# Interleaving the RMSNorm/transpose stage with the first pass of the gated-convolution stage, and loading the GLA weights one stage earlier

## Chip, cores and metric

The kernel runs on one Trainium2 chip, on all 8 cores. Each core takes one of the 8 batch entries (4096 tokens of 1024 channels) and runs the same program; there is no traffic between the cores. The metric is the device time of the slowest core, in microseconds (us).

## The reference, cut to what matters

One hybrid encoder layer and a final norm, for each batch entry:

```python
h = rmsnorm(x, norm_g)                                  # (S, 1024)
q, k, v, z_a, lr_f, lr_b, b_gate, c_gate, h_c, z_c = split(h @ w_in)
# (A) bidirectional gated linear attention (GLA), 4 heads, per-head RMS norm, times silu(z_a)
# (B) short gated convolution
u = c_gate * h_c
conv = conv_w[0]*u[t-1] + conv_w[1]*u[t] + conv_w[2]*u[t+1] + conv_b
y_c = b_gate * conv * silu(z_c)
out = rmsnorm(x + concat([y_a, y_c]) @ w_out, final_g)
```

## The kernel before

Everything after the first norm works on `hT`, the normalized input transposed to channels by tokens, which stays in SBUF (8 channel blocks of 128, 4096 tokens, bf16). The program has four stages with a barrier of all engines behind each of the first three.

1. **Norm and transpose** (lines 299 to 320), a loop over 32 token tiles `t` of 128. SP loads `xt` (3 buffers). ACT does four instructions for a tile: Square with a sum (L291), Ln (L293), Exp (L295), and the scaled copy `xn` (L308). PE turns `xn` over in 8 transposes (L311) into PSUM bank `t % 2`, and DVE multiplies by the norm weight into `hT` (L314). Then comes a barrier.
2. **Gated convolution** (lines 324 to 414), a loop over 8 channel blocks `c`, called passes here, and inside it over 8 groups `g` of 512 tokens. A group has 32 matmuls of 128x512 (L383): four parts (b gate, c gate, h, z) of 8 each, into four of the eight PSUM banks, `b0 = 4 * (g % 2)`. ACT then forms `sg` from part z, the last of the four (L393, L395, L397), and copies part h to `hcs` (L399). DVE makes `bz` (L401, L403) and `u_full` (L405). The convolution of the group before (`conv_group(g - 1)`) alternates POOL (L363), DVE (L367, L371) and POOL (L375). The pass's weights `wc` have two buffers. `load_wc` issues four DMAs from POOL's queue, for one pass ahead; the one for pass 0 stands behind the barrier of stage 1.
3. **GLA** (lines 416 to 725). First a low-rank projection `lrT` (L419, L423) over 8 groups, then for each of 4 heads the q, k and decay work (L472 to L520), a backward scan and a forward scan. The head's weights `wq`, `wk`, `wv`, `wz` are loaded from POOL's queue by `load_qkv` and `load_z`; for head 0 these four DMAs stand behind the barrier of stage 2.
4. **Output projection** (lines 727 to 762): matmuls with `wo` (L750), the residual add, the final norm.

The order of the work is the order of the text. `sc.op` and `sc.dma` append each instruction to the list of its engine, with waits on semaphores worked out from the tiles that it reads and writes, and each engine's list is emitted as it stands:

```python
@block.scalar
def _(e):
    for f in self.q["act"].ops:
        f(e)
```

Of the kernel before, what the change touches and what calls it, by code (L numbers as in the profile page):

```python
# [6 lines left out]
F32 = mybir.dt.float32  # L7
BF16 = mybir.dt.bfloat16
AF = mybir.ActivationFunctionType
ALU = mybir.AluOpType  # L10

D = 1024
# [172 lines left out]
def build(S=4096):  # L185
# [22 lines left out]
    with ExitStack() as st:  # L208
# [87 lines left out]
                  reads=[ts], writes=[ts])  # L296
            return rstd, ts

        with ExitStack() as p1:
            xr = Ring([(sb("xt%d" % i, [128, D], F32, p1), T("xt%d" % i)) for i in range(3)])  # L300
            xnr = Ring([(sb("xn%d" % i, [128, D], BF16, p1), T("xn%d" % i)) for i in range(2)])
            for t in range(NT):
                xt, t_xt = xr.next()
                xn, t_xn = xnr.next()
                bank = t % 2
                sc.dma("sp", xt[:], x_d[t * 128:(t + 1) * 128, :], writes=[t_xt])
                rstd, ts = rms_rstd(xt[:], [t_xt], D, junk[:])
                sc.op("act", lambda e, xn=xn, xt=xt, rstd=rstd: e.activation(out=xn[:], in_=xt[:], func=AF.Copy, scale=rstd),  # L308
                      reads=[t_xt, ts], writes=[t_xn])
                for c in range(KC):  # L310
                    sc.op("pe", lambda e, c=c, bank=bank, xn=xn: e.transpose(  # L311
                        pbh[bank][:, c * 128:(c + 1) * 128], xn[:, c * 128:(c + 1) * 128], ident[:]),
                        reads=[t_xn, t_ident], writes=[pbt[bank]], signal=(c == KC - 1))
                sc.op("dve", lambda e, bank=bank, t=t: e.tensor_tensor(  # L314
                    out=hT[:, :, t * 128:(t + 1) * 128],
                    in0=pbh[bank][:, :].rearrange("p (c t) -> p c t", c=KC),
                    in1=gexp[:], op=ALU.mult),
                    reads=[pbt[bank], t_gexp], writes=[t_hT[t]])
            sc.op("pool", lambda e: e.memset(dummy[:], 0.0), writes=[t_dummy])
            sc.barrier()  # L320

        hT_g = [t_hT[4 * g:4 * g + 4] for g in range(NG)]

        with ExitStack() as p2:
            wcr = Ring([(sb("wc%d" % i, [128, KC, 4, 128], BF16, p2), [T("wc%d_%d" % (i, j)) for j in range(4)])
                        for i in range(2)])
            u_full = sb("u_full", [128, S + 2], F32, p2)
# [19 lines left out]
            for c in range(KC):  # L347
                wc, t_wc = wc_next
                if c + 1 < KC:
                    wc_next = load_wc(c + 1)  # L350
                yc, t_yc = ycr.next()
                bz_of = {}

                def conv_group(g, c=c, yc=yc, t_yc=t_yc):
                    c0 = 1 + g * 512
                    t1, t_t1 = t1r.next()
                    bz, t_bz = bz_of.pop(g)
                    rd = [t_u[g], t_upad]
                    if g > 0:
                        rd.append(t_u[g - 1])  # L360
                    if g < NG - 1:
                        rd.append(t_u[g + 1])
                    sc.op("pool", lambda e: e.tensor_scalar(out=t1[:], in0=u_full[:, c0:c0 + 512],  # L363
                                                            scalar1=cw[:, 1, c:c + 1], scalar2=cb[:, c:c + 1],
                                                            op0=ALU.mult, op1=ALU.add),
                          reads=rd + [t_cw, t_cb], writes=[t_t1])
                    sc.op("dve", lambda e: e.scalar_tensor_tensor(out=t1[:], in0=u_full[:, c0 - 1:c0 + 511],  # L367
                                                                  scalar=cw[:, 0, c:c + 1], in1=t1[:],
                                                                  op0=ALU.mult, op1=ALU.add),
                          reads=rd + [t_cw, t_t1], writes=[t_t1])  # L370
                    sc.op("dve", lambda e: e.scalar_tensor_tensor(out=t1[:], in0=u_full[:, c0 + 1:c0 + 513],  # L371
                                                                  scalar=cw[:, 2, c:c + 1], in1=t1[:],
                                                                  op0=ALU.mult, op1=ALU.add),
                          reads=rd + [t_cw, t_t1], writes=[t_t1])
                    sc.op("pool", lambda e: e.tensor_tensor(out=yc[:, g * 512:(g + 1) * 512], in0=t1[:], in1=bz[:],  # L375
                                                            op=ALU.mult),
                          reads=[t_t1, t_bz], writes=[t_yc])

                for g in range(NG):
                    b0 = 4 * (g % 2)  # L380
                    for part in range(4):
                        for k in range(KC):
                            sc.op("pe", lambda e, part=part, k=k, b0=b0, g=g, wc=wc: e.matmul(  # L383
                                pb[b0 + part][:, :], lhsT=wc[:, k, part, :], rhs=hT[:, k, g * 512:(g + 1) * 512],
                                start=(k == 0), stop=(k == KC - 1)),
                                reads=[t_wc[part]] + hT_g[g], writes=[pbt[b0 + part]], signal=(k == KC - 1))
                    p_b, p_c, p_h, p_z = (pb[b0 + i] for i in range(4))
                    tb, tcg, th, tz = (pbt[b0 + i] for i in range(4))
                    sg, t_sg = sgr.next()
                    hcs, t_hcs = hcr.next()  # L390
                    bz, t_bz = bzr.next()
                    bz_of[g] = (bz, t_bz)
                    sc.op("act", lambda e, sg=sg, p_z=p_z: e.activation(out=sg[:], in_=p_z[:, :], func=AF.Exp, scale=-1.0),  # L393
                          reads=[tz], writes=[t_sg])
                    sc.op("act", lambda e, sg=sg: e.activation(out=sg[:], in_=sg[:], func=AF.Ln, bias=1.0, scale=1.0),  # L395
                          reads=[t_sg], writes=[t_sg])
                    sc.op("act", lambda e, sg=sg: e.activation(out=sg[:], in_=sg[:], func=AF.Exp, scale=-1.0),  # L397
                          reads=[t_sg], writes=[t_sg])
                    sc.op("act", lambda e, hcs=hcs, p_h=p_h: e.activation(out=hcs[:], in_=p_h[:, :], func=AF.Copy),  # L399
                          reads=[th], writes=[t_hcs])  # L400
                    sc.op("dve", lambda e, bz=bz, p_b=p_b, sg=sg: e.tensor_tensor(out=bz[:], in0=p_b[:, :], in1=sg[:], op=ALU.mult),  # L401
                          reads=[tb, t_sg], writes=[t_bz])
                    sc.op("dve", lambda e, bz=bz, p_z=p_z: e.tensor_tensor(out=bz[:], in0=p_z[:, :], in1=bz[:], op=ALU.mult),  # L403
                          reads=[tz, t_bz], writes=[t_bz])
                    sc.op("dve", lambda e, g=g, p_c=p_c, hcs=hcs: e.tensor_tensor(  # L405
                        out=u_full[:, 1 + g * 512:1 + (g + 1) * 512], in0=p_c[:, :], in1=hcs[:], op=ALU.mult),
                        reads=[tcg, t_hcs], writes=[t_u[g]])
                    if g > 0:
                        conv_group(g - 1)
                conv_group(NG - 1)  # L410
                sc.dma("sp", yT_v[:, 8 + c, :], yc[:], reads=[t_yc], tsem=t_yc)
            sc.wait_all("pool", [b[1] for b in ycr.bufs])
            sc.op("pool", lambda e: e.memset(dummy[:], 0.0), writes=[t_dummy])
            sc.barrier()

        with ExitStack() as p3:
            for g in range(NG):
# [5 lines left out]
                sc.op("act", lambda e, g=g: e.activation(out=lrT[:, g * 512:(g + 1) * 512], in_=pb[0][0:32, :], func=AF.Copy),  # L423
                      reads=[pbt[0]], writes=[t_lrT[g]])

            wq = sb("wq", [128, KC, 128], BF16, p3); t_wq = T("wq")
            wk = sb("wk", [128, KC, 128], BF16, p3); t_wk = T("wk")
            wv = sb("wv", [128, KC, 256], BF16, p3); t_wv = T("wv")
            wz = sb("wz", [128, KC, 256], BF16, p3); t_wz = T("wz")
            qf = sb("qf", [128, S], BF16, p3); qb = sb("qb", [128, S], BF16, p3)  # L430
            kf = sb("kf", [128, S], BF16, p3); kb = sb("kb", [128, S], BF16, p3)
            t_qk = [T("qk%d" % g) for g in range(NG)]
# [23 lines left out]
            ysr = Ring([(sb("ystg%d" % i, [128, 2, 512], BF16, p3), T("ystg%d" % i)) for i in range(2)])  # L456
            qscale = 128.0 ** -0.5

            def load_qkv(h):
                sc.dma("pool", wq[:], w_in_v[:, :, OQ + h * 128:OQ + (h + 1) * 128], writes=[t_wq])  # L460
                sc.dma("pool", wk[:], w_in_v[:, :, OK_ + h * 128:OK_ + (h + 1) * 128], writes=[t_wk])
                sc.dma("pool", wv[:], w_in_v[:, :, OV + h * 256:OV + (h + 1) * 256], writes=[t_wv])

            def load_z(h):
                sc.dma("pool", wz[:], w_in_v[:, :, OZA + h * 256:OZA + (h + 1) * 256], writes=[t_wz])

            load_qkv(0)
            load_z(0)
            for h in range(4):
                for g in range(NG):  # L470
                    tok = slice(g * 512, (g + 1) * 512)
# [317 lines left out]
```

How the kernel before makes its waits and increments, by code:

```python
        def emit(e, fn=fn, waits=waits, signal=signal, sem=sem):  # L90
            for (s, v) in waits:
                e.wait_ge(s, v)
            ins = fn(e)
            if signal:
                ins.then_inc(sem, 1)
# [19 lines left out]
        def emit(e, waits=waits, out=out, in_=in_, sem=dsem, kw=kw):  # L115
            for (s, v) in waits:
                e.wait_ge(s, v)
            e.dma_start(out=out, in_=in_, **kw).then_inc(sem, 16)
# [8 lines left out]
        def emit(e, waits=waits):  # L127
            for (s, v) in waits:
                e.wait_ge(s, v)
# [11 lines left out]
            def emit(e, wl=wl):  # L141
                for (s, v) in wl:
                    e.wait_ge(s, v)
```

## Time and profile before

| what | value |
|---|---|
| device time, median of 2 runs | 1670.89 us (1669.09 to 1672.7) |
| the profiled execution's own time | 1667.08 us |
| its span on the slowest core, core 3 | 1665.5 us (cores 1651.4 to 1665.5 us) |
| PE, DVE, ACT, POOL busy, share of the span | 80%, 50%, 49%, 23% |

The span is the time from the first to the last instruction of the slowest core. Busy shares are means over stages of different kinds, so they say little about one stage; the rows below are taken stage by stage. In the rows, PE is TensorE's matmuls and PEld its weight loads, DVE is VectorE, ACT is ScalarE, POOL is GpSimd, SP is SyncE, and a name with a q (POOLq, SPq) is the queue that issues DMAs. L383 is line 383 of the kernel before.

### The profile page before, as it was taken

The page shows a single profiled execution, that of the slowest core. Times are in us where ns is not written, and L with a number is a line of the kernel's source. Part 1 is how long each engine was busy: PE and PEld are TensorE (multiplying, and loading weights), DVE is VectorE, ACT ScalarE, POOL GpSimd, SP SyncE. Part 2 cuts the span into 40 slices and gives each one's busy share as a digit, 9 for nine tenths or more (in the row PEclk, how much of TensorE's full clock was granted, in tenths as well). Part 3 has the DMA queues.
Part 4 walks back from the last instruction along what each step waited for, and adds up shares of the span by engine and source line. Part 5 has one row for each costly group of instructions (what it writes and reads, how often), then busy time and mean ns, then how long its engine had stood idle before and what let it go on. Part 6 is the DMA issues. An engine that isn't in the chain of part 4 may idle for free.

```text
span 1665.5 us, 28667 instructions; the slowest of 8 cores (1651.4 to 1665.5 us)
## 1 busy us (share of the span) xinstructions
PE 1331.8 (80%) x7536; PEld 699.3 (42%) x7536; DVE 839.1 (50%) x1657; ACT 821.4 (49%) x2077; POOL 382.6 (23%) x631
## 2 busy tenths in 40 slices
PE   1329999999999767878777878878778880799997
PEld 1223444444444322655345553555435550344443
DVE  2432454445555518467764768457774670233333
ACT  4872333333333227568764878468775781112221
POOL 1011323333332310134102430133201341000000
PEclk9999999999999979989998999999999995899998
DMA  5645203330330030020102001020100007656763
GB/s 120 179 129 47 44 8 51 51 48 4 51 51 26 0 64 1 2 39 26 28 1 27 21 27 20 1 33 27 33 1 2 14 27 139 184 201 209 239 218 138
DMA packets 100378, 105.38 MB, mean 63 GB/s; under 512 B 51808, under 2 KB 84736, under 8 KB 99200
## 3 DMA queue, kind: packets, MB, share of 16 engines
q1 hardware_dynamic: 42480, 67.80, 13.5%
q0 software_dynamic: 57744, 35.76, 13.0%
q8 instruction: 69, 1.13, 0.3%
q14 instruction: 85, 0.70, 0.1%
HBM read 88.96 MB, written 33.55 MB: 74 GB/s over the span
## 4 chain that ended last, share of the span: by engine, by line
PE 58%; ACT 13%; issue 10%; DVE 10%; DMA 7%; POOL 1%; DVEq 1%; ACTq 1%; SPq 0%; POOLq 0%
PE pb L383 25%; PE pb L750 11%; PE pb L526 7%; DMA yt<-yT_scratch 5%; ACT junk L291 4%; PE pb L622 4%; PE pb L545 3%; DVE cumf L488 2%; PE pb L680 2%; ACT stat L293 1%; ACT stat L295 1%; DVE ktok L547 1%; DVE kf L517 1%; DVE qb L514 1%; PE pb L665 1%
## 5 line engine op out<-in xcount | busy, mean ns | idle before, releaser
L383 PE MATMUL pb<-hT,wc 128*128 128x512 bf16 x2048 | 444.3, 380 | 10.2 <-DMA wc<-w_in 10.2
L383 PEld LDWEIGHTS pb<-hT,wc 128*128 128x128 bf16 x2048 | 200.7, 98 | 253.6 <-issue 13.6
L750 PE MATMUL pb<-wo,yt 128*128 128x512 bf16 x1024 | 226.3, 384 | 45.7 <-DMA yt<-yT_scratch 44.7
L393 ACT ACTIVATE sg<-pb 128x512 f32<-128x512 f32 x64 | 38.3, 598 | 296.4 <-DVE t L371 193.0
L750 PEld LDWEIGHTS pb<-wo,yt 128*128 128x128 bf16 x1024 | 100.9, 99 | 170.9 <-issue 54.0
L526 PE MATMUL pb<-wv,hT 128*128 128x256 bf16 x1024 | 138.1, 280 | 9.5
L657 POOL TENSOR_TENSOR ytok<-t1z,t2z 128x256 bf16<-128x256 f32 x128 | 93.2, 728 | 219.2 <-DVE ystg L686 133.7
L291 ACT ACTIVATE junk<-r 128x1024 bf16<-128x1024 f32 x32 | 33.8, 1057 | 221.2 <-DVE r L754 221.2
L622 PE MATMUL pb<-wz,hT 128*128 128x256 bf16 x1024 | 137.9, 279 | 0.0
L401 DVE TENSOR_TENSOR bz<-pb,sg 128x512 f32<-128x512 f32 x64 | 44.2, 691 | 149.6 <-ACT sg L397 149.6
L526 PEld LDWEIGHTS pb<-wv,hT 128*128 128x128 bf16 x1024 | 97.8, 100 | 39.2 <-issue 26.4
L375 POOL TENSOR_TENSOR yc<-t,bz 128x512 bf16<-128x512 f32 x64 | 81.3, 1270 | 123.3 <-DVE t L371 123.3
L754 DVE TENSOR_TENSOR r<-pb,x 128x512 f32<-128x512 f32 x64 | 44.0, 688 | 130.0 <-PE pb L750 130.0
L547 DVE COPY ktok<-pb 128x128 bf16<-128x128 bf16 x248 | 53.9, 218 | 108.0 <-PE pb L581 94.8
L311 PE MATMUL pb<-ident,xn 128*128 128x128 bf16 x256 | 32.4, 306 | 86.1 <-ACT xn L308 86.1
L622 PEld LDWEIGHTS pb<-wz,hT 128*128 128x128 bf16 x1024 | 96.6, 100 | 10.8
L654 DVE SCALAR_TENSOR_TENSOR t1z<-pb,stat,gng 128x256 f32<-128x256 f32 x128 | 61.9, 484 | 60.5 <-ACT stat L295 42.2
L508 PE MATMUL pb<-hT,wq 128*128 128x512 bf16 x256 | 65.6, 403 | 33.3 <-DVE qb L514 33.3
L545 PE MATMUL pb<-ident,kout 128*128 128x128 bf16 x248 | 54.2, 221 | 47.1 <-ACT kout L538 27.2
L363 POOL TENSOR_SCALAR t<-u_full,cw,cb 128x512 f32<-128x512 f32 x64 | 49.1, 767 | 182.6 <-DVE u_full L405 182.6
L367 DVE SCALAR_TENSOR_TENSOR t<-u_full,cw,t 128x512 f32<-128x512 f32 x64 | 48.1, 752 | 78.6 <-POOL t L363 78.6
L633 DVE TENSOR_TENSOR t2z<-pb,sgz 128x256 f32<-128x256 f32 x128 | 54.4, 425 | 53.1 <-ACT sgz L631 27.2
(112 smaller groups left out, 2216.7 us busy)
## 6 DMA issues: line engine op xcount, KB each, us to landing
xt<-x SPq DMA_DIRECT2D x32, 512.0 KB, 3.7
yt<-yT_scratch SPq DMA_DIRECT2D x32, 512.0 KB, 4.9
x<-x SPq DMA_DIRECT2D x32, 512.0 KB, 5.6
out<-r POOLq DMA_DIRECT2D x32, 512.0 KB, 3.9
wc<-w_in POOLq DMA_DIRECT2D x32, 256.0 KB, 9.0
yT_scratch<-yc SPq DMA_DIRECT2D x8, 1024.0 KB, 5.1
yT_scratch<-ystg SPq DMA_DIRECT2D x32, 256.0 KB, 2.1
wo<-w_out POOLq DMA_DIRECT2D x4, 1024.0 KB, 24.1
```

The costliest lines, as they stand in the source:

```text
L291: sc.op("act", lambda e: e.activation(out=junk_ap, in_=src_ap, func=AF.Square, accum_out=ss), reads=src_ts, writes=[t_junk, ts])
L375: sc.op("pool", lambda e: e.tensor_tensor(out=yc[:, g * 512:(g + 1) * 512], in0=t1[:], in1=bz[:], op=ALU.mult), reads=[t_t1, t_bz], writes ...
L383: sc.op("pe", lambda e, part=part, k=k, b0=b0, g=g, wc=wc: e.matmul(pb[b0 + part][:, :], lhsT=wc[:, k, part, :], rhs=hT[:, k, g * 512:(g + ...
L508: sc.op("pe", lambda e, w_=w_, bank=bank, k=k, tok=tok: e.matmul(pb[bank][:, :], lhsT=w_[:, k, :], rhs=hT[:, k, tok], start=(k == 0), stop ...
L526: sc.op("pe", lambda e, j=j, t=t, k=k: e.matmul(pb[bank][:, j * 256:(j + 1) * 256], lhsT=hT[:, k, t * 128:(t + 1) * 128], rhs=wv[:, k, :], ...
L545: sc.op("pe", lambda e: e.transpose(pview, kout[:], ident[:]), reads=[t_ko, t_ident], writes=[pT])
L547: sc.op("dve", lambda e: e.tensor_copy(out=ktok[:], in_=pview), reads=[pT], writes=[t_kt])
L622: sc.op("pe", lambda e, k=k: e.matmul(pb[bz_][:, 0:256], lhsT=hT[:, k, ch], rhs=wz[:, k, :], start=(k == 0), stop=(k == KC - 1)), reads=[t ...
L633: sc.op("dve", lambda e: e.tensor_tensor(out=t2[:], in0=pb[bz_][:, 0:256], in1=sg[:], op=ALU.mult), reads=[pbt[bz_], t_sg], writes=[t_t2])
L654: sc.op("dve", lambda e: e.scalar_tensor_tensor(out=t1[:], in0=pb[bo][:, 0:256], scalar=rstd, in1=gng[:], op0=ALU.mult, op1=ALU.mult), rea ...
L657: sc.op("pool", lambda e: e.tensor_tensor(out=ytok[:], in0=t1[:], in1=t2[:], op=ALU.mult), reads=[t_t1, t_t2], writes=[t_yt])
L750: sc.op("pe", lambda e, bank=bank, c=c, tt=tt, half=half, yt=yt: e.matmul(pb[bank][:, :], lhsT=yt[:, c, tt * 128:(tt + 1) * 128], rhs=wo[: ...
```

## The change

Stage 1 loses its own loop and its barrier. Its body becomes a function `p1_tile(t)`, and pass 0 of stage 2 calls it for the four tiles of a group ahead of that group's 32 matmuls. The tiles use PSUM banks 0 to 3, so the groups of pass 0 all use banks 4 to 7; later passes alternate as before. Each engine's list in pass 0 thus reads: its part of four tiles, its part of the group, its part of the next four tiles, and so on. The buffers of stages 1 and 2 lie in SBUF side by side, and `load_wc(0)` and `load_wc(1)` stand in POOL's queue ahead of all of it. The tiles `wq`, `wk`, `wv` and `wz` are moved out of stage 3's memory, and head 0's loads of them are issued at the start of pass 7 and no longer behind the barrier of stage 2. That barrier, the instructions and their sizes are unchanged.

```diff
-        with ExitStack() as p1:
-            xr = Ring([... for i in range(3)])
...
-            for t in range(NT):
...
-                bank = t % 2
...
-            sc.op("pool", lambda e: e.memset(dummy[:], 0.0), writes=[t_dummy])
-            sc.barrier()
+        wq = sb("wq", [128, KC, 128], BF16); t_wq = T("wq")
+        wk = sb("wk", [128, KC, 128], BF16); t_wk = T("wk")
+        wv = sb("wv", [128, KC, 256], BF16); t_wv = T("wv")
+        wz = sb("wz", [128, KC, 256], BF16); t_wz = T("wz")
+        p12 = ExitStack()
+        p12.__enter__()
+        p1 = p12
...
+        def p1_tile(t):
+            xt, t_xt = xr.next()
+            xn, t_xn = xnr.next()
+            bank = t % 4
+            sc.dma("sp", xt[:], x_d[t * 128:(t + 1) * 128, :], writes=[t_xt])
+            rstd, ts = rms_rstd(xt[:], [t_xt], D, junk[:])
+            sc.op("act", lambda e: e.activation(out=xn[:], in_=xt[:], func=AF.Copy, scale=rstd),
+                  reads=[t_xt, ts], writes=[t_xn])
+            for c in range(KC):
+                sc.op("pe", lambda e, c=c: e.transpose(
+                    pbh[bank][:, c * 128:(c + 1) * 128], xn[:, c * 128:(c + 1) * 128], ident[:]),
+                    reads=[t_xn, t_ident], writes=[pbt[bank]], signal=(c == KC - 1))
+            sc.op("dve", lambda e: e.tensor_tensor(
+                out=hT[:, :, t * 128:(t + 1) * 128],
+                in0=pbh[bank][:, :].rearrange("p (c t) -> p c t", c=KC),
+                in1=gexp[:], op=ALU.mult),
+                reads=[pbt[bank], t_gexp], writes=[t_hT[t]])
...
+                if c == KC - 1:
+                    load_qkv(0)
+                    load_z(0)
                 for g in range(NG):
-                    b0 = 4 * (g % 2)
+                    if c == 0:
+                        for t in range(4 * g, 4 * g + 4):
+                            p1_tile(t)
+                    b0 = 4 if c == 0 else 4 * (g % 2)
...
+        p12.__exit__(None, None, None)
...
-            wq = sb("wq", [128, KC, 128], BF16, p3); t_wq = T("wq")
...
-            load_qkv(0)
-            load_z(0)
             for h in range(4):
```

## Rows read from the trace of the kernel before

**Rows 1.** Windows by stage: length, busy time (count) PE PEld DVE ACT POOL, PEclk, DMA.
```profile
22.00:118.00 96.00, 31.86 (x254) 24.53 (x255) 37.96 (x31) 84.36 (x161) 0.00 (x0) 1.00 0.56 166
118.00:136.00 18.00, 7.81 (x29) 2.97 (x27) 1.22 (x1) 0.00 (x0) 7.22 (x10) 1.00 0.97 85
186.00:573.00 387.00, 387.00 (x1794) 175.25 (x1792) 194.70 (x281) 131.21 (x224) 135.17 (x136) 1.00 0.23 36
```

**Rows 2.** Groups by line, stage 1: busy, mean ns, idle before and its releaser.
```profile
L308 ACT ACTIVATE xn<-xt,stat 128x1024 bf16<-128x1024 f32 x32 | 36.7, 1148 | 4.9 <-ACT stat L295 0.4
L311 PE MATMUL pb<-ident,xn 128*128 128x128 bf16 x248 | 31.4, 306 | 84.2 <-ACT xn L308 84.2
```

**Rows 3.** Timeline of one tile of stage 1: start, length, engine, line, idle before.
```profile
49.49 1.04 ACT L291 ACTIVATE junk<-xt 128x1024 bf16<-128x1024 f32 x1
...
52.41 1.04 ACT L291 ACTIVATE junk<-xt 128x1024 bf16<-128x1024 f32 x1
...
52.87 1.01 PE L311 MATMUL pb<-ident,xn 128*128 128x128 bf16 x8 [1.91 <-ACT xn L308]
...
53.98 1.23 DVE L314 TENSOR_TENSOR hT<-pb,gexp 128x1024 bf16<-128x1024 bf16 x1 [1.70 <-PE pb L311]
```

**Rows 4.** Timeline of the start: the first loads of x and the first tile.
```profile
14.68 1.69 SPq L118 DMA_DIRECT2D xt<-x  x3
21.98 1.28 ACT L291 ACT_TABLE_LOAD   x1 [21.98 <-DMA xt<-x]
23.27 1.06 ACT L291 ACTIVATE junk<-xt 128x1024 bf16<-128x1024 f32 x1
```

**Rows 5.** Timeline from the last tile of stage 1 through the first group.
```profile
118.62 1.22 DVE L314 TENSOR_TENSOR hT<-pb,gexp 128x1024 bf16<-128x1024 bf16 x1 [1.74 <-PE pb L311]
...
120.71 6.15 POOL L118 DMA_DIRECT2D wc<-w_in  x7 [0.37 <-issue]
...
127.16 7.29 PE L383 MATMUL pb<-hT,wc 128*128 128x512 bf16 x24 [8.64 <-DMA wc<-w_in]
...
127.54 0.15 PEld L383 LDWEIGHTS pb<-hT,wc 128*128 128x128 bf16 x1 [0.28 <-issue]
...
130.95 0.15 PEld L383 LDWEIGHTS pb<-hT,wc 128*128 128x128 bf16 x1 [0.28 <-issue]
131.27 2.69 PEld L383 LDWEIGHTS pb<-hT,wc 128*128 128x128 bf16 x13 [0.17 <-issue]
...
136.05 24.12 PE L383 MATMUL pb<-hT,wc 128*128 128x512 bf16 x111 [1.60 <-DMA wc<-w_in]
138.03 0.60 ACT L393 ACTIVATE sg<-pb 128x512 f32<-128x512 f32 x1 [20.92 <-PE pb L383]
...
139.98 0.58 ACT L399 ACTIVATE hcs<-pb 128x512 f32<-128x512 f32 x1
```

**Rows 6.** Timeline, ACT: the first instruction for the last group of pass 0.
```profile
186.43 0.60 ACT L393 ACTIVATE sg<-pb 128x512 f32<-128x512 f32 x1 [4.38 <-DVE t L371]
```

**Rows 7.** Landing times of the DMAs that write wc, 32 of them.
```profile
DMA to landing us min/median/max: 6.3/9.0/14.4
```

**Rows 8.** Windows around the last matmuls of stage 2, columns as in the first group.
```profile
571.00:575.00 4.00, 2.05 (x10) 0.73 (x8) 1.50 (x2) 1.61 (x3) 1.74 (x2) 1.00 0.00 0
575.00:579.00 4.00, 0.00 (x0) 0.00 (x0) 2.50 (x4) 0.73 (x2) 0.77 (x1) 0.91 0.00 0
```

**Rows 9.** Timeline, PE: the first matmuls of stage 4.
```profile
1422.55 4.00 PE L750 MATMUL pb<-wo,yt 128*128 128x512 bf16 x9 [40.08 <-DMA yt<-yT_scratch]
```

**Rows 10.** Window just behind them, columns as in the first group.
```profile
1425.00:1430.00 5.00, 5.00 (x17) 1.96 (x16) 0.69 (x1) 0.00 (x0) 0.00 (x0) 0.68 0.17 69
```

**Rows 11.** One line of stage 3: PE transposes of the same size, ns min/median/max.
```profile
L545 PE MATMUL pb<-ident,kout x248: 216/216/314, 662.8 to 1368.0; 128*128 128x128 bf16 x124
```

**Rows 12.** Timeline at the start of stage 3: the last weight load, the first q matmuls.
```profile
593.71 0.91 POOL L118 DMA_DIRECT2D wz<-w_in  x1
...
615.95 1.90 PE L508 MATMUL pb<-hT,wq 128*128 128x512 bf16 x8
```

More of the change, by code:

```diff
@@ L297, in rms_rstd @@
             return rstd, ts
-        with ExitStack() as p1:
-            xr = Ring([(sb("xt%d" % i, [128, D], F32, p1), T("xt%d" % i)) for i in range(3)])
-            xnr = Ring([(sb("xn%d" % i, [128, D], BF16, p1), T("xn%d" % i)) for i in range(2)])
-            for t in range(NT):
-                xt, t_xt = xr.next()
-                xn, t_xn = xnr.next()
-                bank = t % 2
[L306 to L318, printed above, removed]
-            sc.op("pool", lambda e: e.memset(dummy[:], 0.0), writes=[t_dummy])
-            sc.barrier()
@@ new lines, in build @@
+        wq = sb("wq", [128, KC, 128], BF16); t_wq = T("wq")
[5 more added lines that the diff above has]
+        p1 = p12
+        xr = Ring([(sb("xt%d" % i, [128, D], F32, p1), T("xt%d" % i)) for i in range(3)])
+        xnr = Ring([(sb("xn%d" % i, [128, D], BF16, p1), T("xn%d" % i)) for i in range(2)])
+        def p1_tile(t):
[15 more added lines that the diff above has]
+                reads=[pbt[bank], t_gexp], writes=[t_hT[t]])
@@ L322, in build, with load_qkv, load_z @@
+        def load_qkv(h):
+            sc.dma("pool", wq[:], w_in_v[:, :, OQ + h * 128:OQ + (h + 1) * 128], writes=[t_wq])
+            sc.dma("pool", wk[:], w_in_v[:, :, OK_ + h * 128:OK_ + (h + 1) * 128], writes=[t_wk])
+            sc.dma("pool", wv[:], w_in_v[:, :, OV + h * 256:OV + (h + 1) * 256], writes=[t_wv])
+        def load_z(h):
+            sc.dma("pool", wz[:], w_in_v[:, :, OZA + h * 256:OZA + (h + 1) * 256], writes=[t_wz])
         hT_g = [t_hT[4 * g:4 * g + 4] for g in range(NG)]
-        with ExitStack() as p2:
+        if True:
+            p2 = p12
@@ L424, in build @@
                       reads=[pbt[0]], writes=[t_lrT[g]])
-            wq = sb("wq", [128, KC, 128], BF16, p3); t_wq = T("wq")
-            wk = sb("wk", [128, KC, 128], BF16, p3); t_wk = T("wk")
-            wv = sb("wv", [128, KC, 256], BF16, p3); t_wv = T("wv")
-            wz = sb("wz", [128, KC, 256], BF16, p3); t_wz = T("wz")
             qf = sb("qf", [128, S], BF16, p3); qb = sb("qb", [128, S], BF16, p3)
@@ L457, in build @@
             qscale = 128.0 ** -0.5
[L459 to L465, printed above, removed]
-            load_qkv(0)
-            load_z(0)
             for h in range(4):
```

## Prediction

> **What bounds the kernel now.** I read the windows by stage first, since the mean shares hide that two neighbouring stages have different limits. In stage 1 ACT is busy for 84.4 of 96 us and PE for 31.9; in passes 1 to 7 of stage 2 PE is busy for all of 387 us and ACT for 131 [rows 1]. Then the groups of stage 1: ACT is idle for 4.9 us in all ahead of `xn`, while PE waits 84.2 us for `xn` [rows 2]. So ACT sets stage 1. The timeline of one tile gives the pitch: Square starts at 49.49 and the next tile's at 52.41, 2.92 us later. From Square's start to the end of `hT` it is 5.72 us (49.49 to 53.98 + 1.23) [rows 3]; the 2.80 us beyond the pitch run beside ACT's next tile. Between the stages PE stands still: the last `hT` ends at 119.84, the weights of pass 0 are asked for only at 120.71, matmuls start at 127.16, stop for the last of the four parts, and run steadily from 136.05 [rows 5]. From 119.84 to 136.05 it is 16.2 us, filled by 24 of the 32 matmuls of the first group.
>
> **The stretch that changes** runs from the first Square at 23.27 [rows 4] to the moment at which ACT gets the last group of pass 0, at 186.43 [rows 6]: 163.2 us. Its parts: 96.6 us of tiles (23.27 to 119.84), 16.2 us of weight wait, 2.0 us for the first group's remaining 8 matmuls (136.05 to 138.03) [rows 5], and 48.4 us for seven more groups at 6.91 us each (138.03 to 186.43) [rows 5, 6]. What follows that moment should be the same in both kernels, as pass 1 starts behind the last matmul of pass 0 either way.
>
> **What is removed.** The barrier and the weight wait, 16.2 us. The loads of pass 0 no longer start at 120.71 but right behind the setup on POOL, and the slowest `wc` load took 14.4 us [rows 7], so they are there before the fourth tile is.
>
> **What is put in its place.** The text of pass 0 says, for ACT: four tiles of group g, then `sg` and `hcs` of group g, then four tiles of group g + 1. ACT's list is emitted as it stands, and `sg` waits for part z, the last of the group's 32 matmuls. These wait for the `hT` of all four tiles. So everything is one chain: ACT's tiles, the tail of the last tile, 32 matmuls, ACT's four instructions, and only then the next tiles. PE's list has the same shape: the next transposes stand behind the group's matmuls and wait for an `xn` that ACT hasn't begun. Nothing runs ahead, although ACT is free while PE multiplies and the other way round. What it costs at each of the seven borders between groups, beyond the 96.6 us of tile work:
> - The tail of the fourth tile, which no longer lies beside a next tile: 5.72 - 2.92 = 2.80 us [rows 3].
> - The hand-over to PE, 0.1 us (PE's transposes end at 53.88, DVE starts at 53.98) [rows 3].
> - 32 matmuls until ACT gets part z, at full clock. Eight took 1.98 us (136.05 to 138.03), and the other 24 come at 216 ns each (6.91 us by 32) [rows 5, 6]: 7.15 us.
> - ACT's four instructions from 138.03 to 140.56; the next starts about 0.10 us ahead of that end, as Square does in the row of one tile (49.49, `xn` before it ending at 49.59): 2.43 us [rows 3, 5].
>
> The sum is 12.48 us, times seven 87.4 us. The last border counts only up to ACT's start, 7.25 us with its hand-over; its tail is in the 96.6. Together 94.6 us against the 16.2 + 2.0 + 48.4 = 66.6 us that stood behind the tiles before. **Serial order alone: +28.0 us.** DVE's and POOL's work on the group before lies beside ACT's next four tiles (11.7 us); by 56 groups in 387 us it is 3.5 us of DVE and 2.4 us of POOL a group [rows 1], so I charge nothing for it; without that cover the first `hT` of the next group would be late, not the fourth, which is the one that counts.
>
> **The clock.** A group's matmuls now come after some 17 us without any but transposes. In the trace, matmuls after such a stretch run at half clock, 1.2 GHz, first: behind stage 1 the weight loads come 426 ns apart from 127.54 to 130.95, and closer from 131.27 [rows 5], so half clock lasted 4.1 us although transposes had run every 2.92 us until 8.6 us before. The granted clock fell at about 578.3 (0.91 as the mean of the 4 us to 579), some 5.2 us after the last matmul of stage 2 at 573.05 [rows 8], earlier than the next group here could come. At stage 4's start half clock lasted from 1422.55 [rows 9] to about 1428.2 (0.68 of full speed as the mean of 5 us) [rows 10], 5.65 us. The transposes don't keep the clock up: in stage 1 one took 306 ns [rows 2], in stage 3, among matmuls, 216 [rows 11]. At half clock half the time is lost, so a start costs 2.0 to 2.8 us by these two; I take 2.4 us, the middle, times eight groups: **+19 us**. The ends: nothing if the clock stays up, and 8 x 6.9 = 55 us if all 32 matmuls of each group ran at half clock. The column of the granted clock reads 1.00 for 118 to 136 [rows 1], where the spacing says half for 4 us, so I go by the spacing.
> By the Trainium skill, page "TensorE: Matmul & The Clock Gate", Part 1, the warm-up costs less than 1% of a typical kernel span and isn't to be fitted to a count of cold matmuls; by that the term would be below 16.7 us. The page has one warm-up in mind, and the rows above speak for eight, so 19 stays.
>
> **The start.** Eight `wc` loads now lie on the DMA engines together with the first loads of x. Before, the first `xt` was asked for at 14.68 and landed at 21.98 [rows 4] with no `wc` beside it. The price of the company isn't in the trace; it is between nothing and the slowest landing of a `wc` load, 14.4 us [rows 7]. I take **+4 us**, nearer the low end, since only the first group's tiles suffer: later ones have over 20 us for four loads.
>
> **The GLA weights.** The four loads of head 0 were the last thing that POOL issued at stage 3's start, `wz` at 593.71; the slowest landing of [rows 7] would have it there at 608. The first q matmul starts at 615.95 [rows 12], behind the low-rank projection, which needs none of them. So loading earlier saves **0**. At pass 7's start the four issues hold up POOL for 3.6 us, as `load_wc` did in passes 0 to 6, with PE busy throughout [rows 1]: 0 as well.
>
> **The sum.** 28 + 19 + 4 = +51 us. The profiled execution's 1667.1 becomes 1718; the median of the runs lies 3.8 us above it, so on that scale 1670.9 + 51 = **1722 us**.
>
> **Rivals.**
> - *The two stages really overlap.* Stage 1 belongs to ACT and stage 2 to PE; were ACT to go on with the next tiles while PE multiplies, pass 0 would be as long as ACT's work: 96.6 + 7 x 2.43 + 7.25 = 120.9 us instead of 163.2, with a cold start in the last group 123, so 40 us less: 1631 us. It decides as soon as `sg` of a group can be passed by the next tile's Square; the order of ACT's list speaks against it, and nothing in the code reorders. Chance 0.04. The Trainium skill, "Perfetto Trace Analysis", Optimization Strategy, says that interleaving regimes with different most-contended engines may improve performance; by that rule it would be this 1631. The rows do show two such regimes, but the interleaving here is by whole groups within one list.
> - *Serial, but the clock stays up.* If a group's matmuls and the transposes suffice to hold full clock, the 19 us fall away: 1670.9 + 28 + 0 to 4 = 1699 to 1703 us, within 2%. For it: the granted clock fell only 5.2 us after matmuls had ended. Against it: transposes did not raise the clock in 90 us of stage 1. Chance 0.07.
> - *Half clock through whole groups.* +28 + 55 + 4: 1758 us. Against it: dense matmuls came up after 4.1 and 5.65 us in both cases seen, and a group lasts longer. Chance 0.03.
> - *The early GLA loads matter* (a hidden wait in stage 3). They could save at most one slowest landing, 14.4 us, but 615.95 hangs on other work. It shifts the sum by less than the range and has no case of its own.
>
> **How the numbers follow.** The forecast, serial with a cold start per group, has 0.86. Its own ends are 28 + 16 + 0 = +44 (2.0 us a start) and 28 + 32 + 12 = +72 (4 us a start, between the rows and the whole group, and most of the start's bound): 1715 to 1743. To bring in part of the clock rival the low end goes to 1700. A measurement of this kernel can tell about 2% from no change, 33 us, that is 1704 us. Slower: the forecast and the long half clock, 0.89 less a little for a forecast that comes out smaller, 0.88. Same: 0.08. Faster: 0.04.
>
> **What would show it.** In the changed trace ACT's `sg` instructions of pass 0 should come some 26.5 us apart in place of 6.9, with ACT idle for about 12 us ahead of each, released by PE's matmuls. The weight loads should be 0.43 us apart for the first ten or so matmuls of every group. From pass 1 to the end all should be as before, only later; the start of stage 3 should be no shorter. The prediction is wrong if Square of tile 4 starts ahead of the first `sg`, if the clock stays up between groups, or if the time from the last group of stage 2 to the first q matmul shrinks.

## The result and the profile after

The changed kernel takes 1723.68 us (median of 11 runs) where the kernel before, run beside it, takes 1672.91: a ratio of 1.0316, with a 95% interval of 1.03 to 1.0333. That is about 53 us more. The profiled executions lie further apart: spans of 1726.3 and 1665.5 us on their slowest cores, 58.5 us in the mean over the eight cores (1717.7 and 1659.2). Comparisons of times rest on executions in which neither die was slowed; two kernels below have none, so the spans of cores 0 to 3, on the die that kept its clock, stand in for their times.

Windows of the changed kernel: the first tiles, pass 0 from its first matmuls, passes 1 to 7, and the start of stage 3, with the columns of [rows 1]:

```profile
31.00:50.00 19.00, 4.05 (x32) 3.10 (x32) 4.39 (x4) 11.71 (x21) 0.00 (x0) 1.00 1.18 179
50.00:246.00 196.00, 103.31 (x481) 50.66 (x482) 57.15 (x62) 88.96 (x168) 12.20 (x12) 0.66 0.23 69
246.00:633.00 387.00, 386.85 (x1793) 175.16 (x1791) 194.44 (x280) 131.12 (x224) 137.40 (x139) 1.00 0.28 40
633.00:676.00 43.00, 19.46 (x69) 6.66 (x70) 4.99 (x7) 7.56 (x13) 5.41 (x6) 0.76 0.06 25
```

Passes 1 to 7 take 387 us as before, with PE busy for 386.85 of them [rows 1]. In pass 0 neither engine is near its limit: in 196 us PE is busy for 103 and ACT for 89. The timeline shows why, here from the first group to the second:

```profile
50.65 8.73 PE L404 MATMUL pb<-hT,wc 128*128 128x512 bf16 x32 [1.48 <-DVE hT L321]
...
59.48 0.60 ACT L414 ACTIVATE sg<-pb 128x512 f32<-128x512 f32 x1 [11.46 <-PE pb L404]
...
61.43 0.58 ACT L420 ACTIVATE hcs<-pb 128x512 f32<-128x512 f32 x1
...
61.90 1.05 ACT L291 ACTIVATE junk<-xt 128x1024 bf16<-128x1024 f32 x1
...
74.30 1.01 PE L318 MATMUL pb<-ident,xn 128*128 128x128 bf16 x8 [2.09 <-ACT xn L315]
75.42 1.22 DVE L321 TENSOR_TENSOR hT<-pb,gexp 128x1024 bf16<-128x1024 bf16 x1 [1.88 <-PE pb L318]
...
76.90 9.25 PE L404 MATMUL pb<-hT,wc 128*128 128x512 bf16 x32 [1.58 <-DVE hT L321]
```

ACT stands still for 11.46 us until the group's last matmul; the next tile's Square starts only behind `hcs`, at 61.90; the matmuls start again at 76.90, behind the fourth `hT`. ACT's later `sg` instructions, on its own timeline, come 25.5 to 27.3 us apart, where 6.91 us lay between them before [rows 5, 6]:

```profile
140.18 0.60 ACT L414 ACTIVATE sg<-pb 128x512 f32<-128x512 f32 x1 [12.97 <-PE pb L404]
167.51 0.60 ACT L414 ACTIVATE sg<-pb 128x512 f32<-128x512 f32 x1 [12.95 <-PE pb L404]
193.00 0.60 ACT L414 ACTIVATE sg<-pb 128x512 f32<-128x512 f32 x1 [11.39 <-PE pb L404]
219.39 0.60 ACT L414 ACTIVATE sg<-pb 128x512 f32<-128x512 f32 x1 [12.28 <-PE pb L404]
246.23 0.60 ACT L414 ACTIVATE sg<-pb 128x512 f32<-128x512 f32 x1 [12.74 <-PE pb L404]
```

The last of them is the end of the stretch in the prediction: 246.23, against 186.43 [rows 6], 59.8 us later. The first q matmul of stage 3, by PE's timeline, is 59.57 us later (615.95 [rows 12]), so next to nothing was given back there:

```profile
675.52 1.90 PE L516 MATMUL pb<-hT,wq 128*128 128x512 bf16 x8
```

The clock between groups, by the windows of the changed kernel (columns as above) and by its weight loads in the second group:

```profile
64.00:66.00 2.00, 0.59 (x6) 0.62 (x7) 0.00 (x0) 1.98 (x2) 0.00 (x0) 0.57 0.01 4
66.00:76.00 10.00, 3.46 (x28) 2.48 (x26) 4.25 (x4) 6.94 (x15) 0.00 (x0) 0.50 0.59 185
76.00:80.00 4.00, 3.10 (x8) 1.17 (x9) 0.65 (x1) 0.00 (x0) 0.00 (x0) 0.50 0.17 67
80.00:82.00 2.00, 2.00 (x8) 0.73 (x6) 0.00 (x0) 0.00 (x0) 0.00 (x0) 0.66 0.00 0
```
```profile
77.28 0.15 PEld L404 LDWEIGHTS pb<-hT,wc 128*128 128x128 bf16 x1 [0.27 <-issue]
...
81.12 0.15 PEld L404 LDWEIGHTS pb<-hT,wc 128*128 128x128 bf16 x1 [0.28 <-issue]
81.46 4.20 PEld L404 LDWEIGHTS pb<-hT,wc 128*128 128x128 bf16 x20 [0.19 <-issue]
```

The clock falls to half at 64.3 (0.57 as the mean of 2 us), 4.9 us after the group's last matmul ended at 59.4, stays there through the transposes, and comes back at 81.4, 4.5 us into the next group's matmuls. The weight loads agree: 0.43 us apart until 81.12.

The start, on the timeline of the changed kernel:

```profile
17.90 20.48 SPq L118 DMA_DIRECT2D xt<-x  x5
...
30.83 1.28 ACT L291 ACT_TABLE_LOAD   x1 [30.83 <-DMA xt<-x]
32.13 1.06 ACT L291 ACTIVATE junk<-xt 128x1024 bf16<-128x1024 f32 x1
...
44.98 1.06 ACT L291 ACTIVATE junk<-xt 128x1024 bf16<-128x1024 f32 x1 [4.09 <-DMA xt<-x]
```

The first Square comes at 32.13 in place of 23.27 [rows 4], and the fourth tile waits another 4.1 us for its x. Part of the delay comes before any load of x: x is asked for at 17.90, not 14.68, behind setup loads that are the same in both kernels. From the asking to the Square it is 14.2 us in place of 8.6.

### The profile page after: what moved, and what is told of

Read it like the earlier page. It is cut to its first block, busy times and chain, and to the rows that moved or that the text cites. A ratio compares the mean times of both kernels' runs of the same rounds, so it can differ in the third digit from the quotient of the medians.

```text
span 1726.3 us, 28593 instructions; the slowest of 8 cores (1712.2 to 1726.3 us)
## 1 busy us (share of the span) xinstructions
PE 1349.5 (78%) x7536; PEld 702.7 (41%) x7536; DVE 839.4 (49%) x1657; ACT 822.0 (48%) x2077; POOL 383.2 (22%) x630
## 4 chain that ended last, share of the span: by engine, by line
PE 56%; ACT 14%; issue 10%; DVE 9%; DMA 8%; POOL 1%; DVEq 1%; ACTq 1%; SPq 0%; POOLq 0%
PE pb L404 25%; PE pb L758 9%; PE pb L534 7%; DMA yt<-yT_scratch 6%; ACT junk L291 4%; PE pb L630 3%; PE pb L553 2%; DVE cumf L496 2%; PE pb L688 1%; DMA xt<-x 1%; PE pb L516 1%; ACT stat L293 1%; ACT stat L295 1%; DVE kf L525 1%; DVE qb L522 1%
## 5 line engine op out<-in xcount | busy, mean ns | idle before, releaser
L404 PE MATMUL pb<-hT,wc 128*128 128x512 bf16 x2048 | 461.8, 390 | 12.6 <-DVE hT L321 12.6
L404 PEld LDWEIGHTS pb<-hT,wc 128*128 128x128 bf16 x2048 | 204.2, 100 | 268.4 <-issue 39.4
```

## The experiments

Theory: the loss is the order of the lists, which makes ACT and PE take turns, with about 19 us of half clock and a dearer start inside it. Rivals: that the groups of pass 0 share four PSUM banks; that the matmuls are slow from shared memory and not from the clock; that the loss comes from the early loads or the new places of the buffers. Ratios are to the kernel before on the same chip.

**Next group's tiles inside this group's matmuls.** The four tiles of group g + 1 are issued between the parts of group g. Banks and DMAs are those of the changed kernel.

```diff
-                    if c == 0:
+                    if c == 0 and g == 0:
                         for t in range(4 * g, 4 * g + 4):
                             p1_tile(t)
...
                     for part in range(4):
...
+                        if c == 0 and g + 1 < NG:
+                            p1_tile(4 * (g + 1) + part)
```

> Pass 0 with the four tiles of the next group issued inside this group's matmuls, one tile behind each of the four parts; banks, DMAs and instructions as in the changed kernel. Theory (the loss is the serial order of the lists): ACT works without waiting for PE, a border between groups costs ACT's 11.7 + 2.43 = 14.1 us in place of 26.5, from the first Square to ACT's start on the last group about 121 to 125 us (163.2 before, 214 in the changed kernel's profile), so about 1640 us with the dearer start of the changed kernel. Rival (the loss is that all groups of pass 0 share banks 4 to 7): the banks are the same here, the groups still wait for DVE to empty them, pass 0 stays near 20 us a group or more and the time stays at 1690 to 1724.

Measured: 1636.57 us, ratio 0.9791 (0.9746 to 0.9837). From the first Square to ACT's start on the last group it is 123.8 us in the mean over the cores, 3.4 of them waits for x; the changed kernel has 213.1. The timeline of its second group:

```profile
61.06 2.75 PE L404 MATMUL pb<-hT,wc 128*128 128x512 bf16 x8 [2.74 <-DVE bz L424]
...
63.28 1.04 ACT L291 ACTIVATE junk<-xt 128x1024 bf16<-128x1024 f32 x1
...
63.62 1.04 PE L318 MATMUL pb<-ident,xn 128*128 128x128 bf16 x8
64.45 2.34 PE L404 MATMUL pb<-hT,wc 128*128 128x512 bf16 x8
...
66.21 1.04 ACT L291 ACTIVATE junk<-xt 128x1024 bf16<-128x1024 f32 x1
...
69.14 1.04 ACT L291 ACTIVATE junk<-xt 128x1024 bf16<-128x1024 f32 x1
...
72.07 0.58 ACT L416 ACTIVATE sg<-pb 128x512 f32<-128x512 f32 x1
```

ACT's tiles keep their pitch of 2.93 us while PE works on the parts, and `sg` at 72.07 waits for nothing. The shared banks do show, as 2.74 us in which PE waits for `bz`, but beside ACT's tiles, where they cost nothing: most groups come about 14.1 us apart, as long as ACT's own work on them. The bank rival falls.

**ACT's list alone.** The next tiles are issued behind all of the group's 32 matmuls, still ahead of `sg`:

```diff
+                    if c == 0 and g + 1 < NG:
+                        for t in range(4 * (g + 1), 4 * (g + 1) + 4):
+                            p1_tile(t)
                     p_b, p_c, p_h, p_z = (pb[b0 + i] for i in range(4))
```

> The next group's four tiles are issued behind this group's 32 matmuls and ahead of ACT's four instructions on them, so ACT's list may run ahead, while PE's list still has the transposes behind all of the matmuls. Theory: ACT gets two tiles ahead (two xn buffers), then waits for PE; a border costs about 17.5 us, the time about 1667 us (1655 to 1680). Rival (bank sharing): 1690 or more.

Measured: 1658.16 us, ratio 0.9925 (0.9902 to 0.9948). Most groups come 17.1 us apart, so the border was about as expected, and the time is 9 us below the 1667 us that I took. ACT's timeline shows where PE's list still holds it:

```profile
97.33 0.58 ACT L423 ACTIVATE hcs<-pb 128x512 f32<-128x512 f32 x1
97.80 1.05 ACT L291 ACTIVATE junk<-xt 128x1024 bf16<-128x1024 f32 x1
...
100.73 1.04 ACT L291 ACTIVATE junk<-xt 128x1024 bf16<-128x1024 f32 x1
...
103.66 1.04 ACT L291 ACTIVATE junk<-xt 128x1024 bf16<-128x1024 f32 x1
...
108.55 1.15 ACT L315 ACTIVATE xn<-xt,stat 128x1024 bf16<-128x1024 f32 x1 [3.17 <-PE pb L318]
109.60 1.04 ACT L291 ACTIVATE junk<-xt 128x1024 bf16<-128x1024 f32 x1
```

Three tiles at the usual pitch, then 5.94 us to the fourth. The third tile's `xn` waits 3.17 us for PE in between: it needs a buffer whose transposes stand behind the matmuls. By PE's timeline a group's 32 matmuls still take 9.4 to 9.6 us from the second group on, so the starts at half clock are still in this kernel, and what it gains on the changed kernel is gained by the order.

**Matmuls in the gaps.** The changed kernel with 24 unused matmuls behind each group and 6 behind each tile's transposes, into banks that are free then; nothing reads these products.

```diff
                         for t in range(4 * g, 4 * g + 4):
                             p1_tile(t)
+                            if g > 0:
+                                keep_warm(3 if t % 4 < 3 else 2, 6, g - 1, wc, t_wc)
...
+                    if c == 0 and g + 1 < NG:
+                        keep_warm(3, 24, g, wc, t_wc)
```

> The changed kernel plus matmuls whose results are not used, in PE's idle time between the groups of pass 0: 24 behind a group's matmuls and 6 behind each tile's transposes, from the second group on. Theory (about 19 us of the loss are matmuls at half clock): groups 1 to 7 run at full clock, 7.15 us from the first matmul to ACT's start in place of 8.5 to 10.1, and the time falls by about 16 us to 1707. Rival (the matmuls are slow because they share memory with other work, not by the clock): no change, 1724, or more if the added matmuls delay transposes.

Measured: 1702.81 us, ratio 1.0197 (1.0159 to 1.0235). PE's timeline over a border, L396 being the added matmuls, L413 the group:

```profile
102.58 5.34 PE L396 MATMUL pb<-hT,wc 128*128 128x512 bf16 x24
108.43 0.61 PE L318 MATMUL pb<-ident,xn 128*128 128x128 bf16 x8 [0.51 <-ACT xn L315]
...
117.26 0.61 PE L318 MATMUL pb<-ident,xn 128*128 128x128 bf16 x8 [1.13 <-ACT xn L315]
117.70 1.46 PE L396 MATMUL pb<-hT,wc 128*128 128x512 bf16 x6
119.34 7.07 PE L413 MATMUL pb<-hT,wc 128*128 128x512 bf16 x32 [0.18 <-DVE hT L321]
```

The group takes 7.07 us in place of 9.25, and eight transposes 0.61 in place of 1.01. The groups come 23.66 to 24.1 us apart, and the stretch is 193.6 us in the mean over the cores, 19.5 less than in the changed kernel. More work on PE made the kernel about 20 us faster (ratio 1.0197 in place of 1.0316): the term was the clock. That is more than the 16 us expected. Groups 1 to 7 give back 17 us of matmuls (67.3 us from first matmul to `sg` in the changed kernel, less 7 x 7.15), and the fourth tile's transposes, which are in the chain too, 0.4 us each time.

**All tiles first.** No interleaving and no barrier, with all early loads and the new places of the buffers kept; groups alternate between the halves of the banks again.

```diff
-                    if c == 0:
-                        for t in range(4 * g, 4 * g + 4):
+                    if c == 0 and g == 0:
+                        for t in range(NT):
                             p1_tile(t)
-                    b0 = 4 if c == 0 else 4 * (g % 2)
+                    b0 = 4 * (g % 2)
```

> All 32 tiles ahead of pass 0 as before the change, groups alternating between the two halves of the banks as before, but without the barrier and with the weights of passes 0 and 1 and head 0's weights loaded early as in the change. Theory: the interleaving is what costs; here the 16.2 us of weight wait turn into one start at half clock, 154.6 us from the first Square to ACT's start on the last group against 163.2; if the first tiles come 7 to 13 us later as in the changed kernel's profile, that is given back: 1672 to 1677. If the late start is no property of the early weight loads: 1664. Rival (the early loads or the new places of the buffers cost the 50 us): 1700 or more.

Measured: 1667.01 us, ratio 0.9984 (0.9964 to 1.0005). The rival that blames loads or places for the loss falls: with all of them kept and only the interleaving taken out, it is gone. On PE's timeline the first group now follows the last transposes:

```profile
126.55 1.01 PE L318 MATMUL pb<-ident,xn 128*128 128x128 bf16 x8 [1.91 <-ACT xn L315]
127.78 12.26 PE L404 MATMUL pb<-hT,wc 128*128 128x512 bf16 x49 [0.22 <-PE pb L318]
```

So the weight wait is gone, but the first Square comes at 29.4 us in the mean over the cores (21.5 in the profile of before), and ACT waits another 3.2 us for x, and the two nearly cancel. 1667 lies 5 us under the low end of the 1672 to 1677 that I gave for a late start.

**The early GLA loads, alone and left out.** Once the kernel before with `load_qkv(0)` and `load_z(0)` at the start of pass 7, once the changed kernel with both back at the start of stage 3.

```diff
+                if c == KC - 1:
+                    load_qkv(0)
+                    load_z(0)
...
-            load_qkv(0)
-            load_z(0)
             for h in range(4):
```

> The kernel before with one part of the change: head 0's four weight loads issued at the start of pass 7. Theory (nothing waits for them): the time of before, within 3 us. Rival (they hide a wait at the start of stage 3): up to 14 us less.

> The changed kernel with head 0's four weight loads back behind the barrier of stage 2. Theory: the time of the changed kernel, 1724 within 3 us. Rival (the early loads had given something back): 1728 to 1738.

Measured: alone 1669.18 us, ratio 1.0008 (0.9989 to 1.0026); left out 1723.94 us, ratio 1.0329 (1.0302 to 1.0356), beside 1.0316 with them. Neither shows a gain.

**The start.** Six kernels move the loads of `wc`. Two have pass 1's loads moved to the third group of pass 0, one of them with the tiles inside the matmuls:

```diff
-                if c + 1 < KC:
+                if 0 < c and c + 1 < KC:
                     wc_next = load_wc(c + 1)
...
+                    if c == 0 and g == 2:
+                        wc_next = load_wc(1)
```

> The changed kernel with the four weight loads of pass 1 moved from the start to the third group of pass 0. Theory (the first loads of x share the DMA engines with 8 weight loads, of which only 4 are needed): the 3 to 4 us of waiting for the fourth tile's x go, and 2 to 5 of the 7 us by which the first Square is late: 1715 to 1719. Rival (the late start is the 4 loads of pass 0, or chance from run to run): 1722 to 1724.

> Both edits: next group's tiles inside this group's matmuls, and the weight loads of pass 1 moved to the third group. Theory: the gains add, 1633 to 1640, about 6 us below the interleaved kernel alone. Rival (pass 1's loads at the start don't matter): the same as the interleaved kernel alone.

The other four let POOL ask for pass 0's weights only when a given x tile has landed, the third or the ninth with all tiles first, the third or the fourth with the tiles inside the matmuls. Pass 1's weights then come behind the seventeenth x tile or at the third group. The cut shows the ninth.

```diff
                             p1_tile(t)
+                            if t == 8:
+                                sc.op("pool", lambda e: e.memset(dummy[:], 0.0), reads=[xr.bufs[2][1]], writes=[t_dummy])
+                                wc, t_wc = load_wc(0)
...
```

> All tiles ahead of pass 0 without the barrier, with pass 0's weights asked for only when the ninth x tile has landed and pass 1's when the seventeenth has. Theory (weight loads beside the first x loads cost the start): first Square at 21 to 22.5 us, no wait for x at the fourth tile, about 9 us less from the first Square to ACT's start on the last group than before, and 1659 to 1662 us where the kernel before takes 1669 to 1671. Rival (the start is lost elsewhere): 1665 to 1669.

> Next group's tiles inside this group's matmuls, with pass 0's weights asked for when the fourth x tile has landed. Theory: first Square at 21 to 22.5 us, no wait for x in the first four tiles, the first group some us late for its weights, 1625 to 1630 us. Rival: 1631 or more, because the late weights of the first group take back what the start gains.

> All tiles ahead of pass 0 without the barrier, as in the run before of that kind, but POOL asks for pass 0's weights only when the third x tile has landed, and for pass 1's when the seventeenth has. Theory (the weight loads at the start make the first Square 7 us late and the fourth tile wait 3 us): the first Square comes at 21 to 22.5 us as in the kernel before, no tile waits for x, and the time is 8 to 10 us below the kernel before, near 1660. Rival (the late first Square has another cause, such as the removed barrier or the places of the buffers): the first Square stays at 26 to 30 us and the time at 1664 to 1668.

> Next group's tiles inside this group's matmuls, with pass 0's weights asked for when the third x tile has landed and pass 1's at the third group. Theory: the first Square at 21 to 22.5 us in place of 26 to 28, the first group's matmuls wait some us for their weights beside ACT's next tiles, and the time is 1625 to 1630. Rival: no change against the run with only pass 1's loads moved, 1631, because the first group then waits for its weights as long as the tiles gain.

The first column of the table is the time from SP's first DMA of x to ACT's first Square, read on the timelines of all eight cores and averaged, since the asking itself scatters (12.9 to 16.1 us, by kernel); the second is ACT's wait for x in the first 60 us, the same way.

| kernel | x asked for to first Square, us | later wait for x, us | time in us, ratio |
|---|---|---|---|
| before | 8.4 | 0 | |
| changed | 13.7 | 3.4 | 1723.68, 1.0316 |
| pass 1's loads late | 13.3 | 0.4 | 1718.61, 1.031 (1.0282 to 1.0339) |
| tiles inside, pass 1's loads late | 12.7 | 0.5 | 1631.3, 0.9785 (0.976 to 0.9809) |
| tiles first, weights behind the third x | 8.4 | 3.3 | spans of cores 0 to 3 in the mean: 1657.4, before 1660.5, ratio 0.998 |
| tiles inside, weights behind the third x | 8.8 | 3.3 | spans of cores 0 to 3 in the mean: 1620.4, before 1660.5, ratio 0.976 |
| tiles first, weights behind the ninth x | 8.3 | 2.5 | 1667.54, 0.998 (0.9965 to 0.9994) |
| tiles inside, weights behind the fourth x | 8.4 | 2.4 | 1633.89, 0.9772 (0.9755 to 0.9789) |

The first column falls into two groups: 12.7 to 13.7 us with pass 0's loads ahead of x, 8.3 to 8.8 without. So pass 0's loads cost the first Square about 5 us, and pass 1's loads the fourth tile 3. But where pass 0's loads stand behind x, ACT waits for x later, beside them, as its timeline shows on core 2, the slowest, of the kernel with the ninth tile:

```profile
53.71 1.06 ACT L291 ACTIVATE junk<-xt 128x1024 bf16<-128x1024 f32 x1 [2.44 <-DMA xt<-x]
57.57 1.06 ACT L291 ACTIVATE junk<-xt 128x1024 bf16<-128x1024 f32 x1 [0.83 <-DMA xt<-x]
82.74 1.06 ACT L291 ACTIVATE junk<-xt 128x1024 bf16<-128x1024 f32 x1 [4.60 <-DMA xt<-x]
```

7.9 us in all on this core, 5.1 in the mean over the cores, behind the loads of pass 0 and of pass 1. My 1659 to 1662 us left that out, and so did the 1660 for the third tile: the price moves with the loads. With the fourth tile and the tiles inside the matmuls, the first group also waits for its weights, 2.4 us in the mean over the cores by PE's timeline, and 1633.89 us lies in the range of the rival that named this wait, not in my 1625 to 1630. My figures for pass 1's loads were half right: the fourth tile's wait went, the first Square hardly moved, and by time the kernel can't be told from the changed one (1.031 and 1.0316). Where the tiles run inside the matmuls, none of these moves can be told from another by time either. Of the kernels run, those with the tiles inside the matmuls beat both given ones; by median the one with pass 1's loads late is first, 1631.3 us.

## Why the prediction was right

The direction, the mechanism and the size hold; one term was too small. On the slowest cores of the two profiled executions the stretch of pass 0 accounts for all of the difference but about one us:

| term | predicted | measured |
|---|---|---|
| serial order | +28.0 us | +27.8, as the remainder: 214.1 us from 32.13 to 246.23, less 163.2, less the two terms inside it (19.0 and 4.1) |
| half clock in eight groups | +19 | +19.0: first matmul to `sg` over the eight groups, 76.2 us, less 8 x 7.15 |
| the start | +4 | +13.0: first Square 8.9 later, of which x asked for 3.2 later, and 4.1 of wait; in the mean over the cores 5.3 of slower landing, 3.4 of wait and 1.9 of later asking, together 10.6 |
| GLA weights | 0 | 0.2 gained at the first q matmul |

- **Serial order.** Shown: two list orders with the same instructions, the same banks and the same early loads take 1724 and 1637 us. Of the difference ACT's list alone brings 66 us, and letting PE's transposes pass the matmuls, so that matmuls at half clock no longer hold up ACT, 22 more. The chain's pieces hold as well: from `sg` to the next group's first matmul it takes 16.95 to 17.42 us on the slowest core, where the prediction's rows add up to 17.0 (2.43 for ACT's four instructions, three tiles of 2.92, 5.72 for the fourth and 0.1).
- **The clock.** Shown by the added matmuls. The groups' starts at half clock cost from 1.4 to 3.0 us each, around the 2.4 taken. By the Trainium skill, "TensorE: Matmul & The Clock Gate", Part 1, the ramp costs below 1% of a typical kernel span, and that sentence speaks of one ramp. The trace agrees for each of the eight, at most 0.2% of 1726 us; together they come to 1.1%. The prediction's words that the page has one warm-up in mind are right of that sentence and not of the whole page.
- **The start** is the step that was mis-sized: 4 us were charged. I took the low end because later groups have time to spare; but the first Square itself is late, and that delays everything. What the loads cause is 8.7 us in the mean (5.3 + 3.4), as the traces with the loads moved show; no run shows it by time, since moved loads were paid for elsewhere. The rest is scatter of setup loads that the change leaves alone: with no weight loads ahead of x, one kernel asked for x as late as 16.1 us in the mean over its cores. The bound of 14.4 us holds it.
- **The sum** of 51 us would have been 56 with the 8.7 us of the start, and 58 to 60 with its scatter; the profiled executions show 58.5 in the mean over the cores and 60.8 on the slowest. The timed ratio gives 53, since the profiled run of before (1667.1) lies under the median of its runs and that of the changed kernel (1727.9) over its own. The median 1723.68 beside 1722 is thus partly luck; the terms are the better test.
- **Rivals.** The overlap of 1631 us did not come with the change, but it came with the order that the rival lacked: 1631 to 1637. By the Trainium skill, "Perfetto Trace Analysis", Optimization Strategy, interleaving such regimes may improve performance; the runs agree for the order that runs one group ahead (ratio 0.9791) and disagree for the one that doesn't (1.0316). The serial kernel with full clock was priced at 28 to 32 us over the kernel before and measured at 33 (ratio 1.0197), when the clock was held up by force from the second group on; the dearer start and the faster transposes are both in that, so the close figure is partly luck.

## What to carry to other kernels

Interleaving two stages with different limits overlapped nothing here, because each block's producer and consumer instructions stand in the same engine's list in program order. Issue the next block's producers ahead of this block's consumers, on every engine that has both (here ACT and PE). Before fusing, write down each engine's list over one border and add up the chain; that sum came out right to a us here. A load that is moved early can be paid by the loads that it now lies beside.

## What was not expected of the hardware

- Four weight loads of 256 KB beside the x stream made the first Square about 5 us later. Where ACT works through its tiles without a pause, they made it wait for x for 2.4 to 3.5 us, in the mean over the cores, with much scatter between cores (4.60 us at 82.74 on one, 0.35 on another). At the third group of pass 0 they cost no wait in the changed kernel, where ACT stands still between groups, and 0.3 to 1.2 us with the tiles inside the matmuls. Without them the stream keeps up: in stage 1 of the kernel before only two cores have a later tile that waits for x, 0.3 and 0.6 us.
- The first group's weight loads in the changed kernel are 0.43 us apart at 51 to 54 us while the granted clock reads 1.00; from 64.3 on the column and the spacing agree. So in these traces the column is no evidence before its first change.
- Eight transposes take 0.61 us when matmuls around them hold the clock and 1.01 when not: they run at the clock that is granted, but 90 us of them in stage 1 did not raise it.
